# Delta-rule mixer: head lengths summed on column strips, the last gated tiles computed between the small products, the head norm inside the output projection

**Profile.** How to read it: one execution, slowest core, us unless ns; L and a number is a source line. 1 busy time by engine, 2 the same in 40 slices (tenths; PEclk the granted TensorE clock), 3 DMA queues, 4 the chain that set the end, 5 groups by cost and what they waited for, 6 DMA issues and landing times. The chain is left out here.

```text
span 2409.7 us, 30314 instructions
## 1 busy us (share of the span) xinstructions
PE 2289.7 (95%) x12798; PEld 1712.0 (71%) x12798; DVE 974.6 (40%) x1670; ACT 745.1 (31%) x1237; POOL 179.4 (7%) x198
## 2 busy tenths in 40 slices
PE   6999999989999999999899999999998989999997
PEld 3545655767888877875757888887885667888885
DVE  3022266334332334846334432433237663432433
ACT  2124311233222223444223332322124663331331
POOL 0003200000000000021000000000215550000000
PEclk8999999899999998989699999998999999999999
DMA  7150011311223112200022222211521002222210
GB/s 314 38 232 36 1 37 63 150 70 70 88 88 112 73 61 108 87 1 36 1 113 90 78 105 105 105 43 72 171 71 36 2 26 81 105 101 76 103 70 35
DMA packets 17111, 195.84 MB, mean 81 GB/s; under 512 B 2000, under 2 KB 3152, under 8 KB 5072
## 3 DMA queue, kind: packets, MB, share of 16 engines
q1 hardware_dynamic: 15824, 189.67, 21.1%
q10 hardware_dynamic: 1152, 4.23, 0.4%
HBM read 189.70 MB, written 2.10 MB: 80 GB/s over the span
## 5 line engine op out<-in xcount | busy, mean ns | idle before, releaser
L1723 DVE TENSOR_TENSOR wsp_mlp<-ring,wsp_mlp 128x1024 fp32r<-128x1024 f32 x128 | 156.9, 1225 | 437.8 <-ACT wsp_mlp L1685 437.8
L1685 ACT CAST wsp_mlp<-ring 128x1024 fp32r<-128x1024 f32 x128 | 134.3, 1049 | 349.1 <-PE psum L1670 344.6
L1667 PE MATMUL psum<-hs_mlp,wsp_mlp 128*128 128x512 f32 x512 | 201.8, 394 | 8.1 <-DVE hs_mlp L1556 8.1
L1667 PE MATMUL psum<-acts_mlp,wsp_mlp 128*128 128x512 f32 x512 | 202.6, 396 | 0.0
L1670 PE MATMUL psum<-hs_mlp,wsp_mlp 128*128 128x512 f32 x512 | 201.3, 393 | 0.0
L1669 PE MATMUL psum<-hs_mlp,wsp_mlp 128*128 128x512 f32 x512 | 201.3, 393 | 0.0
L1669 PE MATMUL psum<-acts_mlp,wsp_mlp 128*128 128x512 f32 x512 | 199.4, 390 | 0.0
L1670 PE MATMUL psum<-acts_mlp,wsp_mlp 128*128 128x512 f32 x512 | 199.4, 389 | 0.0
L1723 DVE TENSOR_TENSOR wsp_ffn<-ring,wsp_ffn 128x1024 fp32r<-128x1024 f32 x66 | 80.9, 1225 | 236.6 <-ACT wsp_ffn L1685 236.6
L1685 ACT CAST wsp_ffn<-ring 128x1024 fp32r<-128x1024 f32 x66 | 69.2, 1049 | 259.9 <-PE psum L1670 259.9
L1667 PE MATMUL psum<-hs_ffn,wsp_ffn 128*128 128x512 f32 x352 | 137.9, 392 | 8.4 <-DVE hs_ffn L1559 8.4
(11 more groups left out here) (443 smaller groups left out, 3947.8 us busy)
## 6 DMA issues: line engine op xcount, KB each, us to landing
ring<-weights SPq DMA_DIRECT2D x85, 2048.0 KB, 8.2
ring<-weights SPq DMA_DIRECT2D x3, 1024.0 KB, 6.6
xT<-xin SPq DMA_DIRECT2D x2, 1024.0 KB, 6.8
cst<-consts ACTq DMA_DIRECT2D x1, 1841.0 KB, 13.6
ring<-weights SPq DMA_DIRECT2D x1, 1280.0 KB, 5.3
mixT<-ctxin ACTq DMA_DIRECT2D x1, 1024.0 KB, 15.1
ring<-weights SPq DMA_DIRECT2D x2, 512.0 KB, 3.3
hT<-arena_low SPq DMA_DIRECT2D x8, 128.0 KB, 2.3
```

What stands on the lines that cost most here:

```text
L1667: pe.matmul(tile_bank(g, j), w_hi, src[:, 0, k0 + i, :], start=(first and i == 0), stop=False)
L1685: act.copy(wsp[:, q % 2, 0, :], raw_view(q)).then_inc(s["w_hi"], 1)
L1723: dve.tensor_tensor(wsp[:, q % 2, 1, :], raw_view(q), wsp[:, q % 2, 0, :].bitcast(F32), ALU.subtract).then_inc(s["w_lo"], 1)
```

**Starting point.**

| what | value |
|---|---|
| median of 3 executions | 2414.09 us (2409.7 to 2414.21) |
| profiled execution, its own time | 2411.47 us |
| span of its trace | 2409.7 us |
| TensorE matmuls busy | 2289.7 us, 95% of the span |
| TensorE weight loads busy | 1712.0 us, 71% |
| VectorE busy | 974.6 us, 40% |
| ScalarE busy | 745.1 us, 31% |
| GpSimd busy | 179.4 us, 7% |
| mean granted TensorE clock | 0.959 of full |
| the mixer's changed stages | about 1028 to 1270 us of the span |

**Task.**

```python
def gdn_shortconv_mixer(h, w_in, qkv_conv, a_log, dt_bias, o_norm, sc_conv, w_out):
    ...
    qkv, z, a, b, b_gate, c_gate, hs = jnp.split(h @ w_in, _split_points(sizes), axis=-1)
    qkv = jax.nn.silu(causal_dwconv(qkv, qkv_conv))
    q, k, v = [t.reshape(b_sz, t_len, GDN_HEADS, GDN_HEAD_DIM) for t in jnp.split(qkv, 3, axis=-1)]
    g = -jnp.exp(a_log.astype(f32)) * jax.nn.softplus(a.astype(f32) + dt_bias.astype(f32))
    beta = jax.nn.sigmoid(b.astype(f32))
    o = gated_delta_rule_chunked(l2_normalize(q), l2_normalize(k), v, g, beta)
    o = rms_norm_2(o, o_norm) * jax.nn.silu(z.reshape(b_sz, t_len, GDN_HEADS, GDN_HEAD_DIM).astype(f32))
    y_a = o.reshape(b_sz, t_len, GDN_WIDTH).astype(h.dtype)
    y_b = b_gate * causal_dwconv(c_gate * hs, sc_conv)
    return jnp.concatenate([y_a, y_b], axis=-1) @ w_out
# 512 tokens, width 1024, 8 heads of 64; y_a and y_b are 512 wide each.
# gated_delta_rule_chunked: per chunk, u and w from a unit-triangular solve, then
# a scan over the chunks that carries the state of each head.
```

**Change tried.** Five things are changed. (1) The squares of the head lengths are summed by one 512-column product for each tile of 128 channels, on a strip of 32 output columns, instead of four products with two columns each; ScalarE takes the root of the sums, and TensorE turns them back so that VectorE finds them by token. The decay sums are two products instead of eight. (2) The scaling of the keys and the queries is interleaved with the gate tiles in VectorE's order, and takes eight banks instead of four. (3) Half of the diagonal pieces for the solve are taken by GpSimd instead of ScalarE. (4) Tile 8 is computed in the solve, tile 9 in the solve and in u/w, tile 10 in u/w and tile 11 in the scan; their weights are scaled by ScalarE in the solve's block, where one ring slot fewer is set aside for scratch; u and w use two banks each. (5) The head norm lies inside the output projection, which takes the input in the order 4 to 7, 0 to 3: sums and turn in its first unit, spreading in its second. The mixer's semaphores are cleared for reuse later.

```diff
-    out += [("delta0", 0), ("delta1", 0), ("ev6", SLOT)]
+    out += [("delta0", 0), ("ev6", SLOT)]
...
-                for k in (2 * q, 2 * q + 1):
+                for k in (2 * order[q], 2 * order[q] + 1):
...
+        def head_sums(pe, out, k, sq):
+            a = 32 * (k % 4)
+            return pe.matmul(out[a:a + 32, :], C("blk64")[:, 0:P:4], sq, start=True, stop=True)
+        def turn_sums(pe, out, rows):
+            for c in range(TT):
+                last = pe.transpose(out[:, c * P:(c + 1) * P], rows[:, c * P:(c + 1) * P], ident)
+            return last
...
+                def turn_lengths():
+                    for b in range(2):
+                        pe.wait_ge(rooted, b + 1)
+                        turn_sums(pe, tile(8 + b), hT[:, b, :]).then_inc(rows_turned, 1)
...
                         pe.wait_ge(len_sq, 8)
                         for k in range(8):
-                            for i in range(TT):
-                                at = 2 * (k * TT + i)
-                                last = pe.matmul(tile(8)[:, at:at + 2], hT[:, k, i * P:(i + 1) * P],
-                                                 C("blk64")[:, 0:P:64], start=True, stop=True)
+                            last = head_sums(pe, tile(8 + k // 4), k, hT[:, k, :])
                         last.then_inc(sum_done, 1)
-                    unit(pe, q)
+                    unit(pe, q, {3: turn_lengths} if q == 15 else {})
...
-                sc_tile(pe, 0, tile(12))
+                sc_tile(pe, 0, tile(8), range(0, 2))
+                for r in range(4, 8):
+                    pe.wait_ge(bank_out, 9 + r)
+                    spread_of(r)
+                    if r == 5:
+                        sc_tile(pe, 0, tile(8), range(2, 4))
...
-                act.activation(sums[:, 0:64], tile(8)[:, 0:64], ACT.Sqrt, bias=epsc[:, 0:1], scale=1.0)\
-                   .then_inc(rooted, 1)
-                silu(11)
+                for b in range(2):
+                    act.activation(hT[:, b, :], tile(8 + b), ACT.Sqrt, bias=epsc[:, 0:1], scale=1.0).then_inc(rooted, 1)
...
+                    pool.wait_ge(mt_set, h + 1)
+                    for r in range(4):
+                        q = slice(32 * r, 32 * r + 32)
+                        link(pool.tensor_scalar(inner_turned[q, TT * h:TT * h + TT, :], c4(mt[:, h, :])[q, :, q], -1.0,
+                                                None, ALU.mult))
...
                     sc_copy(act, 4 + i, bank(4 + i))
+                    if i == 1:
+                        sc_scale(act, 2, range(KD))
...
                 pe.wait_ge(sc_out, 8)
+                sc_tile(pe, 8, bank(4), range(0, 3))
...
                     last.then_inc(cross_done, 1)
+                sc_tile(pe, 8, bank(4), range(3, 6))
...
                     last.then_inc(y6_done, 1)
+                sc_tile(pe, 8, bank(4), range(6, 8))
+                sc_tile(pe, 9, bank(5), range(0, 1))
...
                     last.then_inc(z6_done, 1)
+                sc_tile(pe, 9, bank(5), range(1, 4))
...
                     last.then_inc(w_done, 1)
+                    if p == 0:
+                        sc_tile(pe, 9, bank(5), range(4, 6))
+                    elif p == 1:
+                        sc_tile(pe, 9, bank(5), range(6, 8))
+                    elif p == 2:
+                        sc_tile(pe, 10, bank(6), range(2, 4))
...
                     last.then_inc(u_done, 1)
+                    if p == 1:
+                        sc_tile(pe, 10, bank(6), range(0, 2))
+                    elif p == 2:
+                        sc_tile(pe, 10, bank(6), range(4, 6))
+                sc_tile(pe, 10, bank(6), range(6, 8))
...
-                sc_scale(act, 2, range(KD))
...
-                        sc_tile(pe, 8, bank(3), range(2 * c - 2, 2 * c))
+                        sc_tile(pe, 11, bank(3), range(2 * c - 2, 2 * c))
...
+        steps = projection(["evo0", "evo1"], mixT, None, hs, wsp, ready=head_ready, order=(2, 3, 0, 1))
...
+                def sum_heads():
+                    pe.wait_ge(o_sq, 4)
+                    for k in range(4):
+                        last = head_sums(pe, bank(4), k, hT[:, k, :])
+                    last.then_inc(o_sum, 1)
+                def turn_heads():
+                    pe.wait_ge(o_root, 1)
+                    turn_sums(pe, bank(5), hT[:, 4, :]).then_inc(o_turned, 1)
+                def spread_heads():
+                    pe.wait_ge(o_inv, 1)
+                    for k in range(4):
+                        spread_row(pe, bank(row_bank[k]), k).then_inc(o_row, 1)
+                steps.on_pe(pe, {0: {1: sum_heads, 3: turn_heads}, 1: {0: spread_heads}})
...
+                steps.low(dve, 0)
+                dve.wait_ge(o_turned, 1)
+                dve.reciprocal(rstd[:, 0:32], bank(5)[:, 0:T:16]).then_inc(o_inv, 1)
+                steps.low(dve, 1)
+                head(0)
+                head(1)
+                steps.low(dve, 2)
+                head(2)
+                head(3)
+                steps.low(dve, 3)
+                steps.on_dve(dve, begun=4)
...
-        project(["evo0", "evo1"], mixT, None)
```

More of the change, by code:

```diff
@@ L199, in program @@
     with ctx:
-        made, cleared = [], []
+        made, cleared, taken = [], [], []
         def sem(name):
             if cleared:
-                return cleared.pop()
-            made.append(ctx.enter_context(nc.semaphore(f"{name}_{len(made) + 1}")))
-            return made[-1]
+                taken.append(cleared.pop())
+            else:
+                made.append(ctx.enter_context(nc.semaphore(f"{name}_{len(made) + 1}")))
+                taken.append(made[-1])
+            return taken[-1]
         def sb(name, shape, stack=None):
@@ L362, in program, with split_products @@
         f_at = dict.fromkeys(f_names, 0)
-        def split_products(names, src, hs, wsp, tokens=(), gain=None, flip=0, between=None, ready=None):
+        def split_products(names, src, hs, wsp, tokens=(), gain=None, flip=0, between=None, ready=None,
+                           order=(0, 1, 2, 3)):
             s, b0 = f_sems, dict(f_at)
@@ L400, in low @@
                 if q < 4:
-                    for k in (2 * q, 2 * q + 1):
-                        dve.wait_ge(s["nrm_hi"], b0["nrm_hi"] + k + 1)
+                    for i in range(2):
+                        k = 2 * order[q] + i
+                        dve.wait_ge(s["nrm_hi"], b0["nrm_hi"] + 2 * q + i + 1)
                         hi = hs[:, 0, k, :].bitcast(F32)
@@ L427, in unit @@
                             if g in tokens:
-                                last = pe.matmul(out, hs[:, b, 2 * u + i, j * P:(j + 1) * P],
+                                last = pe.matmul(out, hs[:, b, k0 + i, j * P:(j + 1) * P],
                                                  wsp[:, q % 2, a, i * 512:(i + 1) * 512], **ends)
@@ L1417, in program, with projection @@
         x_set, sq_set = sem("x_set"), sem("sq_set")
-        def projection(names, src, gate, hs, wsp, ready=None):
+        def projection(names, src, gate, hs, wsp, ready=None, order=(0, 1, 2, 3)):
             sum_bank[0] = 0
@@ L1424, in projection, with on_pe @@
             projected[0] += 8
-            high, low, unit, group_done = split_products(names, src, hs, wsp, ready=ready)
-            def on_pe(pe):
+            high, low, unit, group_done = split_products(names, src, hs, wsp, ready=ready, order=order)
+            def on_pe(pe, inside={}):
                 def add_square(n):
@@ L1432, in on_pe @@
                 for q in range(8):
-                    unit(pe, q)
+                    unit(pe, q, inside.get(q, {}))
                     if q >= 5:
@@ L1837, in program @@
         space_free = sem("space_free")
[L1838 to L1841, removed]
+        spare = claim("delta0") % RING
+        used(space_free, 1)
         sc_slot.append(claim("ev6"))
@@ L1916, in blocks @@
             return ap.rearrange("p (e n) -> p e n", n=n)
-        inner, lanes, rank1, xt32 = (ring[:, spare[0], 1024 * i:1024 * i + 1024] for i in range(4))
-        x32, y32 = (ring[:, spare[1], 1024 * i:1024 * i + 1024] for i in range(2))
+        inner, lanes, rank1, xt32 = (ring[:, spare, 1024 * i:1024 * i + 1024] for i in range(4))
+        x32, y32 = inner, rank1
         inner_turned = inner.rearrange("p (i e) -> p e i", e=NE)
         pair64 = cv[:, 4:8, :].rearrange("p a n -> p (a n)")
-        u_v = ring[:, spare[0], 0:2048].rearrange("p (h c n) -> p h c n", h=GH, c=TT)
-        w_t = ring[:, spare[0], 2048:4096].rearrange("p (a n) -> p a n", a=4)
+        u_v = ring[:, spare, 0:2048].rearrange("p (h c n) -> p h c n", h=GH, c=TT)
+        w_t = ring[:, spare, 2048:4096].rearrange("p (a n) -> p a n", a=4)
         def state(c):
@@ L1935, in program, with spread_row @@
         norm_order = (4, 5, 6, 7, 0, 1, 2, 3)
-        k_bank = (5, 6, 7, 4)
+        k_bank = (9, 10, 11, 12)
+        v_bank = (13, 14, 15, 9)
+        rows_turned = sem("rows_turned")
```

(143 more changed lines are left out.)

62 lines of the change are left out of this document (37 added, 25 removed).

**Forecast.** The prediction took TensorE to set the length of the changed stages, which run one after another, and summed its time by stage: 10 - 5 + 2 + 23 = 30 us less, so 2384 us, range 2370 to 2402.

**After the run.** The kernel now needs 1.8% less time.

The changed kernel takes 2369.14 us (median of 4 executions, 2367.01 to 2373.15) against 2414.15 us before: a ratio of 0.982 with a 95% interval of 0.9802 to 0.9837, 45 us less. In a second set it took 2371.88 us beside 2412.6 us, a ratio of 0.9827 (0.9811 to 0.9844). The profiled execution of the changed kernel is the slowest of its first set (2373.15 us, span 2371.3 us), so the two traces show 38 us of the difference.

A forecast was written before the change was run, and what follows sets the result against it.

The forecast's parts named there:

- the head lengths: End of the input projection: sums on four column strips at about 2 us, eight transposes adding 1 us; 10 us less.
- the solve's small products: Solve, at granted clock 0.59: mixed tiles put in between fit almost free if long products raise the clock; 5 us more.
- u and w with the gap behind them: Stage after the solve, at clock 0.50, with a 6 us gap while ScalarE scales the last weights; 2 us less.
- the head norm: Before the output projection: 36 us to the first projection unit become about 13 of start-up, sums, turns, spreads and stalls; 23 us less.
- The way to a slower kernel: Clock stays at half, moved tiles cost 44 us not 22, projection start stalls 10 us more, full-price strips: about 2420 us.

**Why the prediction was right, and where its terms were off.**

The forecast added up TensorE's time by stage: 10 us less for the head lengths, 5 us more for the solve's small products, 2 us less for u and w with the gap behind them, 23 us less for the head norm. That gave 30 us less, 2384 us. Measured were 45 us less in the first set and 41 us in the second; the changed stages, from the head lengths to the output projection's first sum of squares, took 252.90 us before and 212.14 us after, 40.8 us less. The direction was right, and so was the sign of every term, but each was sized too cautiously; 2369.14 us lies 0.9 us below the forecast range of 2370 to 2402 us, the second median of 2371.88 us inside it. To a faster kernel the forecast gave a chance of 0.87; it is faster by 1.8%, and the whole interval of the ratio, 0.9802 to 0.9837, lies below 1.

**The main cause** is that three tiles of long products moved out of the stretch ahead of the output projection and into the solve and the stage of u and w, where they took almost no time on balance. With all three computed behind the scan instead, the kernel took 2392.21 us against 2371.88 us, 20 us more: there they need 23.6 us, while the solve and u and w together are only 2.7 us longer with them (49.77 us) than without (47.06 us). What pays for them is the granted clock, which rose from a mean of 0.59 to 0.94 in the solve and from 0.50 to 1.00 in u and w, to the upper of its two levels, 2.4 GHz, where it had lain at or near 1.2 GHz. Tile 8 inside the solve does nearly all of it. Measured with tiles 9 and 10 behind the scan, the solve lasted 23.70 us with tile 8 and 24.01 us without it, and the unchanged work of u and w behind it 12.81 against 23.05 us.

Point by point:

- *The head lengths, forecast 10 us.* Measured 12.1 us (20.98 to 8.91 us). The eight sums take 1.95 us in place of 11.80. With the same eight products at full width the stretch takes 13.79 us: about 7 us come from fewer and longer products and shorter decay sums at a clock of 1.00 instead of 0.67, which also quickens the unit behind them, and 4.9 us from the four strips running side by side. The Trainium skill's page "TensorEngine Tiling (Array Packing)", section Key Properties, says that different tiles of the array can run in parallel; the trace agrees, 7.11 us at full width against 1.95 us on strips. The forecast's working, about 2 us for the sums, 1 us for the turning and a unit back at 5.76 us, comes to 10.7 us, which it rounded down; what it left out is the shorter decay sums (1.85 us for sixteen instructions before, 0.53 us for four after), 1.3 us.
- *The solve's small products, forecast 5 us longer.* Measured 2.2 us longer (24.18 to 26.39 us), with twelve products more. The forecast allowed for part of the clock; it came back almost wholly.
- *u and w with the gap behind them, forecast 2 us shorter.* Measured 4.7 us shorter (28.07 to 23.38 us). The size was near by luck, for the mechanism was another: the forecast let the tiles inside u and w raise the clock and so pay for themselves. They cost 10.6 us there, the usual 0.88 us each. What pays is the clock that u and w receive from the solve, with 12.81 us at full clock, and the 5.0 us that vanish since the last weights are scaled earlier (28.07 to 23.05 us, both at half clock).
- *The scan, not in the forecast.* It began at the lower clock before and at the full one after: 23.37 to 22.09 us, 1.3 us.
- *The head norm, forecast 23 us.* Measured 25.7 us (71.45 to 45.72 us from the scan's end to the projection's first sum of squares). Most of that is the tiles that left, which need 23.6 us when they are put back behind the scan. Where the norm lies counts too: put back into a block of its own, the kernel was 7.5 us slower in the stages, since 18.55 us pass bare instead of 4.40 us of start and 7 us more inside the projection.
- *The stretch from the spreading to the solve, not in the forecast.* The new order of scaling and GpSimd's share of the diagonal pieces fall into it. It got 0.8 us longer (84.85 to 85.65 us), and no run separates the two.
- *The way to a slower kernel* was a clock that stays at half between the small products, a projection that stalls at its start, and strips at full price. The clock's means were 0.94 and 1.00, the projection's start cost 4.40 us and one wait of 1.34 us, and the price of the strips at full width would have been 4.9 us.

What each step measures by itself depends on where the tiles lie: 12.1, 21.1, 7.5 and 5.0 us make 45.6, but the stages gained 40.8. With all three tiles behind the scan they add up. That kernel's stages are 19.7 us shorter than those of the kernel before: 12.1 us in the head lengths, 5.0 us in the gap, and only 3.2 us from the scan's start to the projection's first sum of squares (94.82 to 91.58 us), less 0.6 us lost in between. Moving the tiles brings the other 21.1 us. So the norm's new form and place are worth about 3 us while the tiles stand ahead of it, and 7.5 us once they are gone; that the tiles beside the norm had been covering its chain before fits this, but no run puts them back beside it.

**What to carry to other kernels.**

Look at the granted clock of a stage before counting its work: a row of small products that holds TensorE busy may run at half clock, and long products that must be done anyway may be free there. In this kernel they belonged first into the stage where the clock falls, not into the one that merely receives it: the eight products of one gate tile in the solve, instead of behind the scan, were worth 18 us of stage time (15 us by the medians), the sixteen of the two other tiles, spread over the rest of the solve and u and w, only 2.8 us (5 to 8 us by the medians). A short chain over several engines that has no other work beside it belongs between the matmuls of the next large stage, with an order of its inputs that lets that stage begin without it; here that was worth 7.5 us.

**What the runs showed of the hardware.**

The granted clock was carried from one stage into the next. The same 128 matmul instructions of u and w ran for 12.81 us at 1.00 when TensorE entered them from a solve at 0.93, and for 23.05 us at 0.50 when it entered them from a solve at 0.61, although the engine was busy for 22.12 of those 23.05 us.

The Trainium skill's page "TensorE: Matmul & The Clock Gate", Part 1, says that the default state is throttled, and activity releases the throttle. The trace bears out the two levels, but the 22.12 busy us of u and w did not release it here.

How the clock came back differs from case to case. In the changed kernel it came back in the solve towards the end of three products of 512 columns. With all but one product of each tile left out, it stayed at 0.50 behind the single one in the solve and came back as the single one in u and w ended. With all three tiles behind the scan it came back in the scan without any long product, at 1175.5 us, during products with 128 columns. Which property of the work decides, these runs do not show.

Eight products of 128x512 f32 on strips of 32 output columns took 1.95 us, and 7.11 us at full width, 3.6 times as long, though a single instruction lasts about 600 ns either way.
